# A rotated TensorE loop over routed blocks, and scatter-adds that may overlap inside one expert

**Profiler page.** The page is one execution under the profiler, slowest core; times in us unless marked ns, Lnnn a source line. Parts: engine busy times, 40 slices in busy tenths (PEclk is TensorE's granted clock), DMA queues, the critical chain, the costliest instruction groups (busy, mean ns, idle before and its releaser), DMA issues.

```text
span 2760.2 us, 49351 instructions
## 1 busy us (share of the span) xinstructions
PE 2543.3 (92%) x11232; PEld 1855.3 (67%) x11233; DVE 1569.3 (57%) x2796; ACT 1141.9 (41%) x1514; POOL 1397.6 (51%) x1726
## 2 busy tenths in 40 slices
PE   5999999998899997999999999999999999999980
PEld 2754665534466666777787877788877777787770
DVE  4689969986676775333343344435544554454535
ACT  5133222233233232344444444445555555555532
POOL 2011123024666664455555555566777677766751
PEclk9999999997899999999999999999999999999995
DMA  8262604465232325677777777788988898888978
GB/s 249 96 126 73 214 27 66 170 239 175 100 107 93 107 77 207 167 198 198 196 193 205 202 194 219 205 252 234 286 258 257 262 292 258 258 257 260 268 213 293
DMA packets 304953, 534.61 MB, mean 194 GB/s; under 512 B 38597, under 2 KB 204485, under 8 KB 304120
## 3 DMA queue, kind: packets, MB, share of 16 engines
q1 hardware_dynamic: 250248, 352.77, 38.7%
q0 software_dynamic: 51472, 173.70, 26.4%
q10 hardware_dynamic: 3168, 7.34, 0.7%
HBM read 395.75 MB, written 138.00 MB: 193 GB/s over the span
## 4 chain that ended last, share of the span: by engine, by line
PE 37%; issue 17%; POOL 9%; POOLq 7%; DVE 2%; DMA 1%; ACT 0%; SPq 0%; another core or an unknown queue 0%; ACTq 0%
PE psm L1168 27%; PE psm L1112 6%; POOL arena L2366 3%; PE psm L1161 2%; POOL arena L2363 2%; POOL st L2356 2%; POOLq L2362 2%; POOLq L2384 1%; POOLq L2383 1%; POOLq L2375 1%; POOL arena L2376 1%; PE psm L1190 1%; PE psm L1136 1%; POOL acc_d L2380 1%; POOL st L2388 1%
## 5 line engine op out<-in xcount | busy, mean ns | idle before, releaser
L1168 PE MATMUL psm<-whi,xhi 128*128 (+1 forms) x1424 | 574.3, 403 | 37.5 <-issue 24.6
L1168 PE MATMUL psm<-whi,xlo 128*128 (+1 forms) x1424 | 557.9, 392 | 0.0
L1168 PE MATMUL psm<-wlo,xhi 128*128 (+1 forms) x1424 | 556.9, 391 | 0.0
L2097 DVE TENSOR_TENSOR arena<-psm,arena 128x256 f32<-128x256 f32 x178 | 75.5, 424 | 603.3 <-ACT arena L1574 603.3
L1168 PEld LDWEIGHTS psm<-whi,xhi 128*128 128x128 f32 x1424 | 268.6, 189 | 109.6 <-issue 58.5
L2371 POOL TENSOR_TENSOR wlo<-raw,whi (+1 forms) x64 | 330.8, 5169 | 18.6 <-ACT whi L1606 18.6
L1168 PE MATMUL psm<-whi,hhi 128*128 (+1 forms) x712 | 295.5, 415 | 21.9 <-POOL wlo L2371 14.6
L1574 ACT ACTIVATE arena<-psm 128x256 f32<-128x256 f32 x178 | 68.5, 385 | 578.7 <-PE psm L1168 573.7
L2380 POOL DMA_INDIRECT acc_d<-arena x162 | 278.9, 1722 | 56.2 <-issue 51.1
L1168 PEld LDWEIGHTS psm<-whi,xlo 128*128 128x128 f32 x1424 | 268.2, 188 | 57.7
L1168 PEld LDWEIGHTS psm<-wlo,xhi 128*128 128x128 f32 x1424 | 269.1, 189 | 51.0
(11 more groups left out here) (387 smaller groups left out, 3996.3 us busy)
## 6 DMA issues: line engine op xcount, KB each, us to landing
raw<-in_we_gate_dram SPq DMA_DIRECT2D x64, 1024.0 KB
raw<-in_we_up_dram SPq DMA_DIRECT2D x64, 1024.0 KB
raw<-in_we_down_dram SPq DMA_DIRECT2D x64, 1024.0 KB, 5.1
arena<-in_w_ada_dram SPq DMA_DIRECT2D x12, 2048.0 KB
arena<-in_x_dram SPq DMA_DIRECT2D x32, 512.0 KB, 4.2
h_d<-arena SPq DMA_DIRECT2D x17, 512.0 KB, 2.7
arena<-in_w_in_dram SPq DMA_DIRECT2D x16, 512.0 KB, 5.4
mix_d<-bo SPq DMA_DIRECT2D x32, 256.0 KB, 2.3
```

Of the source, the lines that this page charges most:

```text
L1168: m = TE.matmul(o, a, w, start=(n == 0), stop=(n == len(todo) - 1))
L2097: tt(htmp, psm[:, bank, 0:DE], sigb, ALU.mult).then_inc(s_hm_ready, 1)
```

**Old kernel.**

| what | value |
|---|---|
| median of 3 runs | 2760.79 us (2759.81 to 2764.53) |
| span of the profiled execution | 2760.2 us |
| busy: TensorE (PE), its weight loads (PEld), VectorE, ScalarE, GpSimd | 92%, 67%, 57%, 41%, 51% |
| scatter-adds (acc_d<-arena), count and mean issue on GpSimd | 162, 1722 ns |
| GpSimd's weight splits (wlo<-raw,whi, L2371), count and mean | 64, 5169 ns |
| 2400 to 2600 us: PE busy, granted clock, DMA share | 193.16 us of 200, 1.00, 0.90 |

**Task.**

```python
def block_fn(args):
    tok, w, e = args
    return swiglu(x_pad[tok], we_gate[e], we_up[e], we_down[e]) * w[:, None]

ys = lax.map(block_fn, (row_tok.reshape(n_blocks, MOE_BLOCK), row_w.reshape(n_blocks, MOE_BLOCK), block_e))
out = jnp.zeros((n_tok + 1, d), hf.dtype).at[row_tok].add(ys.reshape(n_rows, d))
...
x = x + gt_f * rms_norm(routed[:n_tok] + shared, g_post_ffn[l])
```

**Patch.** On TensorE the loop body starts after gate_up instead of before it: gate_up of the next block ends the body, its register load stands before turn_h, and one step is peeled differently at both ends. On GpSimd the scatter-adds alternate between two semaphores and two index columns. A table (fences) holds for each block how many scatter-adds of the other parity must have landed before its own may start: for the first block of an expert that includes the one just before it, otherwise the one three before. The release of ScalarE's copy (s_y_free) moves behind split_low and waits for the scatter-add two before.

```diff
--- before.py
+++ after.py
@@ -361,7 +361,9 @@
         s_disp_out = sem("disp_out")
         s_idx_ready = sem("idx_ready")
         s_idy_ready = sem("idy_ready")
-        s_ya_out = sem("ya_out")
+        s_ya_out0 = sem("ya_out0")
+        s_ya_out1 = sem("ya_out1")
+        s_turns_ready = sem("turns_ready")
 
 
         UNITS = [(g, k) for g in range(2) for k in range(KD)]
@@ -530,7 +532,7 @@
         idxg = [cut2(1, dt=U32, base=W) for _ in range(2)]
         nbi = cut2(1, dt=I32, base=W)
         nbm = cut2(1, dt=I32, base=W)
-        idxs = cut2(1, dt=U32, base=W)
+        idxs = [cut2(1, dt=U32, base=W) for _ in range(2)]
         bef, news, rone = (cut2(NROW, base=W)[0:1, :] for _ in range(3))
         mf = cut2(1, base=W)[0:1, :]
         assert cur[0] <= 3904, cur[0]
@@ -543,6 +545,8 @@
 
         n_split, n_come, n_base = (ly[0:1, NROW + n * E:NROW + (n + 1) * E].bitcast(I32) for n in range(3))
         ordi, splits = (ytok[0:1, n * NROW:(n + 1) * NROW].bitcast(I32) for n in range(2))
+
+        turns, fences = (bof[0:1, 5 * P + n * (NROW - 2):5 * P + (n + 1) * (NROW - 2)].bitcast(I32) for n in range(2))
         xg = [xbr[:, 0:1024], xbr[:, 1024:2048]]
         XH, XL = (a[:, :].rearrange("p (k t) -> p k t", k=KD) for a in (xhi, xlo))
         HH, HL = (a[:, :].rearrange("p (f t) -> p f t", f=FE) for a in (hhi, hlo))
@@ -1279,15 +1283,21 @@
                 turn_h(j, 1)
             shared_down(NT - 1, NT)
 
-            def routed_step(b, w):
-                o = pe.value_load(ordi[0:1, bass.ds(b - NT, 1)], min_val=1, max_val=E)
-                q = pe.value_load(ordi[0:1, bass.ds(b - (NT + 1), 1)], min_val=1, max_val=E)
+            def routed_gate_up(b, o):
                 pe.wait_ge(s_wlo_ready, o)
                 gate_up(b, ((o + 1) & 1) * WSLOT)
+
+            def routed_rest(b, w, q):
                 turn_rows(b + 1, 1 - w)
                 pe.wait_ge(s_wlow_ready, q)
                 down(b - 1, ((q + 1) & 1) * WSLOT)
+
+            def routed_step(b, w):
+                q = pe.value_load(ordi[0:1, bass.ds(b - (NT + 1), 1)], min_val=1, max_val=E)
+                routed_rest(b, w, q)
+                o = pe.value_load(ordi[0:1, bass.ds(b - (NT - 1), 1)], min_val=1, max_val=E)
                 turn_h(b)
+                routed_gate_up(b + 1, o)
 
             pe.wait_ge(s_be_back, 1)
             turn_rows(NT, 0)
@@ -1296,12 +1306,15 @@
             turn_rows(NT + 1, 1)
             turn_h(NT)
             pe.wait_ge(s_br_ready, 1)
-            routed_step(NT + 1, 1)
+            routed_gate_up(NT + 1, pe.value_load(ordi[0:1, 1:2], min_val=1, max_val=E))
             nb = pe.value_load(nbi[0:1, 0:1], min_val=TOPK, max_val=NB)
-            with pe.Fori(NT + 2, nb + NT, 2) as b:
-                routed_step(b, 0)
-                routed_step(b + 1, 1)
+            with pe.Fori(NT + 1, nb + (NT - 1), 2) as b:
+                routed_step(b, 1)
+                routed_step(b + 1, 0)
             nb = pe.value_load(nbi[0:1, 0:1], min_val=TOPK, max_val=NB)
+            q = pe.value_load(ordi[0:1, bass.ds(nb - 2, 1)], min_val=1, max_val=E)
+            routed_rest(nb + (NT - 1), 1, q)
+            turn_h(nb + (NT - 1))
             q = pe.value_load(ordi[0:1, bass.ds(nb - 1, 1)], min_val=1, max_val=E)
             pe.wait_ge(s_wlow_ready, q)
             down(nb + (NT - 1), ((q + 1) & 1) * WSLOT)
@@ -2086,6 +2099,10 @@
                 do(V.tensor_tensor_scan(ordf, rone, news, 0.0, ALU.mult, ALU.add))
                 do(ts(bef, ordf, mf, None, ALU.is_lt), ts(rone, ordf, mf, None, ALU.min))
                 do(tt(bef, bef, news, ALU.mult), V.tensor_copy(ordi, rone))
+                dve.wait_ge(s_turns_ready, 1)
+                do(V.tensor_copy(rone[:, 0:NB], turns))
+                do(stt(rone[:, 0:NB], news[:, 1:NB + 1], 16.0, rone[:, 0:NB], ALU.mult, ALU.add))
+                do(ts(fences, rone[:, 0:NB], 16.0, None, ALU.max))
                 V.tensor_copy(splits, bef).then_inc(s_br_ready, 1)
 
             def rows_low(b):
@@ -2347,6 +2364,9 @@
                     for n in range((i - 2) * TOPK, (i - 1) * TOPK):
                         PO.indirect_dma_start(rows_d, bass.IndirectOffsetOnAxis(di[:, n:n + 1], 0), pay[:, n, :], None).then_inc(s_disp_out, 16)
 
+            for o in (s_bo_out0, s_bo_out1):
+                pool.wait_ge(o, 16 * (len(bok) // 2))
+            PO.iota(turns, pattern=[[16, NB // 2], [0, 2]], base=0, channel_multiplier=0).then_inc(s_turns_ready, 1)
             pool.wait_ge(s_disp_out, 16 * NT * TOPK)
             PO.dma_start(tabl, rows_d.rearrange("(p b) w -> p b w", p=P)).then_inc(s_rows_back, 16)
             pool.wait_ge(s_rows_back, 16)
@@ -2371,24 +2391,29 @@
                 PO.tensor_tensor(wlo[:, bass.ds(slot + WG, FE * D)], raw[:, bass.ds(slot + WG, FE * D)],
                                  whi[:, bass.ds(slot + WG, FE * D)], ALU.subtract).then_inc(s_wlow_ready, 1)
 
-            def add_block(b, w):
+            def add_block(b, w, first=False):
                 c = pool.value_load(berow[0:1, bass.ds(b + (3 * P - NT), 1)], min_val=0, max_val=NCOL - 2)
-                PO.tensor_copy(idxs, tabl[:, bass.ds(c, 1), 0].bitcast(U32)).then_inc(s_idy_ready, 1)
+                PO.tensor_copy(idxs[w], tabl[:, bass.ds(c, 1), 0].bitcast(U32)).then_inc(s_idy_ready, 1)
+                if not first:
+
+                    x = pool.value_load(fences[0:1, bass.ds(b - (NT + 1), 1)], min_val=16, max_val=16 * NB)
+                    pool.wait_ge([s_ya_out0, s_ya_out1][1 - w], x)
                 pool.wait_ge(s_idy_ready, b - (NT - 1))
                 pool.wait_ge(s_y_act, b + 1)
                 hold()
-                PO.indirect_dma_start(acc_d, bass.IndirectOffsetOnAxis(idxs, 0), yb[w], None, compute_op=ALU.add).then_inc(s_ya_out, 16)
+                PO.indirect_dma_start(acc_d, bass.IndirectOffsetOnAxis(idxs[w], 0), yb[w], None, compute_op=ALU.add)\
+                  .then_inc([s_ya_out0, s_ya_out1][w], 16)
 
             def step(b, w, first=False):
                 f = pool.value_load(splits[0:1, bass.ds(b - NT, 1)], min_val=0, max_val=1)
                 o = pool.value_load(ordi[0:1, bass.ds(b - NT, 1)], min_val=1, max_val=E)
                 gather(b + 3, b - (NT - 4), 1 - w)
-                if not first:
-                    pool.wait_ge(s_ya_out, (b - (NT + 1)) * 16)
-                    PO.tensor_tensor(st[:, 59:60], mhalf[:, :], mhalf[:, :], ALU.add).then_inc(s_y_free, 1)
-                add_block(b - 1, 1 - w)
+                add_block(b - 1, 1 - w, first)
                 with pool.If(f > 0):
                     split_low((o & 1) * WSLOT, o + 1)
+                if not first:
+                    pool.wait_ge([s_ya_out0, s_ya_out1][w], ((b - (NT + 2)) >> 1) * 16 + 16)
+                    PO.tensor_tensor(st[:, 54 + w:55 + w], mhalf[:, :], mhalf[:, :], ALU.add).then_inc(s_y_free, 1)
 
             pool.wait_ge(s_be_back, 1)
             for w in range(2):
@@ -2411,11 +2436,10 @@
                 step(b, 0)
                 step(b + 1, 1)
             nb = pool.value_load(nbi[0:1, 0:1], min_val=TOPK, max_val=NB)
-            before = pool.value_load(nbm[0:1, 0:1], min_val=TOPK - 1, max_val=NB)
-            pool.wait_ge(s_ya_out, before * 16)
+            pool.wait_ge(s_ya_out0, nb * 8)
             PO.tensor_tensor(st[:, 59:60], mhalf[:, :], mhalf[:, :], ALU.add).then_inc(s_y_free, 1)
-            add_block(nb + (NT - 1), 1)
-            pool.wait_ge(s_ya_out, nb * 16)
+            add_block(nb + (NT - 1), 1, first=True)
+            pool.wait_ge(s_ya_out1, nb * 8)
             PO.tensor_tensor(st[:, 58:59], mhalf[:, :], mhalf[:, :], ALU.add)
             pool.wait_ge(s_xr_in0, nb * 8 + 32)
             PO.tensor_tensor(st[:, 57:58], mhalf[:, :], mhalf[:, :], ALU.add)
```

**Predicted.** TensorE was taken to set the time in the loop over routed blocks. From 2760.8 us, 12 us for the loop's edge and 3 us for earlier splits were subtracted, giving about 2746 us, range 2726 to 2764.

**Effect.** The kernel now needs 3.0% less time.

The changed kernel takes 2678.49 us (2670.64 to 2684.4, 4 runs) against 2762.66 us before: ratio 0.9696, 95% interval 0.9672 to 0.972, some 84 us faster.

A forecast was written before the change was run, and what follows sets the result against it.

The forecast's parts named there:

- That, some 44 us, is all the change can win here.: Routed loop: TensorE's idle before gate_up, 25.9 us, and before down, 17.8 us, was taken as all there is to win.
- The loop's edge: Between turn_h and gate_up: branch costs 0.2 to 0.3 us at some 74 edges; half of 23.1 us returns, 12 us.
- The scatter-adds are mostly off the path: On GpSimd: down waits for the weight split instead; starting a few splits earlier may give back 3 of 14.6 us.
- The way to a slower kernel: Routed loop: branch costs as much, load before turn_h bare at 0.18 us per step, 29 us more, about 2789; slower 0.17.

**Why the prediction was wrong.**

The direction was right and the size was not: 2746 us was forecast, with 2726 as the lower end, and 2678.49 was measured. The main cause of the gain is that two stoppers of TensorE went at once. Its sequencer had two register loads to do ahead of every gate_up, and the loop's branch as well ahead of every second one; with the branch, or with a slow load, that took longer than the 2.0 us or so by which it runs ahead of the matmuls, and left 52.0 us of gaps in the loop. And GpSimd let each scatter-add land before it issued the next, 276.2 us of waiting between 1200 and 2650 us, and so ran late with the weight splits and gathers that TensorE needs, another 26.5 us. After the change 1.9 us of the 78.5 are left, and the loop is 83.2 us shorter.

- *"That, some 44 us, is all the change can win here."* This step failed first. It took the idle shown ahead of gate_up and down, 25.9 + 17.8 us, as the whole loss. By the starts of the matmuls the gaps of that same stretch, with those ahead of the transposes, were 73.1 us. The idle column begins at a modelled end some 0.2 us after the next matmul could have started, so the short gaps at the loop's 80 edges hardly showed.
- *The loop's edge: "half of the 23.1 us back, 12 us".* The mechanism was half right, the term mis-sized: with the rotation alone the gaps ahead of gate_up fell from 52.0 to 3.2 us. The prediction put 0.2 to 0.3 us of branch at each of some 74 edges and found that this fits the 23.1 us. It fitted by chance: 20.2 of the 25.9 us shown stood at 23 gaps in which a register load took over 0.6 us, a cost that the prediction put at nothing, and by starts 25 such gaps hold 27.3 of the 52.0 us. The prediction said the two loads were hidden and the branch was not. In fact neither is bare by itself. With the branch left where it was and one load moved behind gate_up, 7.3 us of gaps remained; with no branch there but two loads, 29.1 us. It was the sum, 2.33 us of sequencer work against a lead of about 2.0 us, and beside a second load any that took over 0.6 us added its excess.
- *"The scatter-adds are mostly off the path", 3 us.* This failed too. With the scatter-adds changed alone the kernel took 2726.19 us, a ratio of 0.9871 (0.9844 to 0.9899), about 36 us. The prediction argued that the split follows a copy and a scatter-add of the block before and so can't come earlier. But the scatter-add ahead of it was itself late, 5.94 us after its copy on average and 8.15 us in the last quarter, because it waited for the landing of another. When every scatter-add in the changed kernel was again made to wait for the one before it, the kernel took 2737.87 us, and 59 of the 84 us were gone, though another way: ScalarE's copy waited 285.7 us for its release, and TensorE 26.8 + 16.8 us for VectorE's low parts, which come behind that copy, and for no split.
- *The parts were summed as if they stood alone.* TensorE's rotated loop alone gave 20 us (2740.99 us; ratio 0.9927, 0.990 to 0.9953) and the scatter-adds alone 36 us; together 84. In the loops of the profiled runs the parts are 36.1 and 36.8 us, together 83.2, so 10 us come only together: with TensorE faster and GpSimd unchanged, the gaps ahead of down and of the rows' transposes, which GpSimd causes, rose from 26.5 to 35.8 us. The remaining difference in the rotation's own run lies outside the loop, which began 5.4 us later and was followed by a tail 4.0 us longer; no run explains that.
- *The way to a slower kernel, a bare load ahead of turn_h in every step, 29 us.* It didn't happen: the gaps ahead of turn_h exceed their least by 0.1 us in all, and with the load put behind turn_h instead the kernel took 2680.47 us, as the changed kernel. The 0.18 us a step behind this price stands on no row that the prediction names.

**What to carry to other kernels.**

Measure TensorE's gaps from start to start at each change of stage, since short gaps drown in the modelled ends. Count what the sequencer does between two bursts, registers and branch together, against how far it runs ahead, and spread the loads over the stages before moving the loop. An engine that waits for its own transfers can be late for everyone behind it, however low its busy share: look at how long its work starts after the data were ready, and expect two such brakes to hide each other's size.

**What the runs showed of the hardware.**

A register load takes 0.29 us in the median, 0.27 (SyncE) to 0.31 us (VectorE) by engine in the kernel before. In the eight profiled kernels 1201 of 19,625 loads in the loop took over 0.6 us, up to 1.87 us; 1196 of them ended 1 to 4 us after a scatter-add's issue had ended on GpSimd, a window that holds 3879 loads, and 5 were among the 15,746 outside it. Which engine suffers moves with the schedule: 30 slow loads on TensorE, 68 on ScalarE, 71 on VectorE and 4 on GpSimd before; 18, 1 and 0 after, with 86 on GpSimd itself. That the landing scatter-add is what slows them is inferred from this; no run took it away. With one load ahead of gate_up and no branch, the slowest on TensorE, 1.23 us, left a gap 0.04 us over the least; with two, one of 1.17 us left 0.76 us; with one and the branch, one of 1.20 us left 0.40 us. The branch itself took 0.22 us in the median.
